# Output products of two feature blocks placed in the last steps of both mixers

## What was changed

Of the output products, those of the first 512 columns for the feature blocks 0 and 1 are made in the mixer's last seven steps, each bank as soon as its earlier reader is done (`fill`). Their high parts are made by ScalarE and their low parts by VectorE into buffers of their own in the last unit; feature blocks 2 and 3 are split in steps 4 to 6 of the drain. The output stage then splits blocks 4 to 7, then 0 and 1 (for the second columns), and starts its first half with block 2.

```diff
+                def fill(m, k):
+                    out, high, low = core.ps[:, m, :], ahead.hi[:, k], ahead.lo[:, k]
+                    pe.wait_ge(core.split.sem, core.split.at(ITEMS + k + 1))
+                    pe.wait_ge(core.lo_done.sem, core.lo_done.at(k + 1))
+                    nc.tensor.matmul(out, first_hi[:, k, m * P:(m + 1) * P], high, start=(k == 0), stop=False)
+                    nc.tensor.matmul(out, first_hi[:, k, m * P:(m + 1) * P], low, start=False, stop=False)
+                    return nc.tensor.matmul(out, first_lo[k][:, m * P:(m + 1) * P], high, start=False, stop=False)
+                def fill_both(m):
+                    fill(m, 0)
+                    fill(m, 1)
...
+                def last_fills():
+                    if SHARED:
+                        fill_both(2)
+                        pe.wait_ge(core.probs_t_dve.sem, core.probs_t_dve.at(ITEMS + 1))
+                        fill_both(5)
+                        pe.wait_ge(core.probs_t_act.sem, core.probs_t_act.at(ITEMS + 1))
+                        fill_both(6)
+                    pe.wait_ge(core.heads_out.sem, core.heads_out.at(ITEMS + 1))
+                    fill_both(7)
+                    pe.wait_ge(core.kq_hi.sem, core.kq_hi.at(made(1, ITEMS)))
+                    pe.wait_ge(core.turned_used.sem, core.turned_used.at((ITEMS if SHARED else EACH) + 1))
+                    fill(4, 0).then_inc(core.split_used.sem, 1)
+                    fill(4, 1).then_inc(core.split_used.sem, 1)
...
+                    end = t if isinstance(u, int) and u == NG * UNITS else None
...
+                    if end == 1 and not SHARED:
+                        fill(0, 1)
...
+                    if end == 4:
+                        scores_taken()
+                        if SHARED:
+                            fill(1, 0)
+                        else:
+                            queries_taken()
+                            fill(3, 0)
...
+                    if end == 5 and SHARED:
+                        fill(1, 1)
                     a = at("out")
                     if a:
+                        if end == 5 and not SHARED:
+                            fill(1, 1)
+                            fill(2, 0)
...
+                            if end == 0:
+                                pe.wait_ge(core.acc_used_act.sem, core.acc_used_act.at(ITEMS + 1))
+                                fill_both(0)
+                            if end == 3:
+                                queries_taken()
+                                fill_both(3)
...
+                    if end is not None and not SHARED:
+                        if end == 0:
+                            pe.wait_ge(core.acc_used_act.sem, core.acc_used_act.at(ITEMS + 1))
+                            fill(0, 0)
+                        if end == 4:
+                            fill(3, 1)
+                            fill(1, 0)
+                        if end == 5:
+                            fill(2, 1)
+                            pe.wait_ge(core.probs_t_dve.sem, core.probs_t_dve.at(ITEMS + 1))
+                            fill(5, 0)
+                        if end == 6:
+                            fill(5, 1)
+                            pe.wait_ge(core.probs_t_act.sem, core.probs_t_act.at(ITEMS + 1))
+                            fill_both(6)
...
+                    if end == DEPTH_ - 1:
+                        last_fills()
...
+                    if isinstance(u, int) and u == NG * UNITS - 1 and t in (1, 3):
...
+                        act.activation(first_hi[:, t // 2], columns[:, t // 2], ACT.Copy).then_inc(core.hi_done.sem, 1)
+                    if isinstance(u, int) and u == NG * UNITS and t in (4, 5):
...
+                        act.activation(t_hi[:, t - 2], columns[:, t - 2], ACT.Copy).then_inc(core.hi_done.sem, 1)
...
+                    if isinstance(u, int) and u == NG * UNITS - 1 and t in (2, 4):
...
+                        dve.tensor_tensor(first_lo[k][:], columns[:, k], first_hi[:, k].bitcast(F32), ALU.subtract).then_inc(core.lo_done.sem, 1)
+                    if isinstance(u, int) and u == NG * UNITS and t == DEPTH_ - 1:
+                        for k in range(2, 4):
+                            dve.wait_ge(core.hi_done.sem, core.hi_done.at(k + 1))
+                            dve.tensor_tensor(t_lo[:, k], columns[:, k], t_hi[:, k].bitcast(F32), ALU.subtract).then_inc(core.lo_done.sem, 1)
```

In out_and_gate (mixer_out has the same, in its own words):

```diff
+    LATER, SPLITS = (4, 5, 6, 7, 0, 1), KT + 2
...
-                sp.wait_ge(core.lo_done.sem, core.lo_done.at(KT))
+                sp.wait_ge(core.lo_done.sem, core.lo_done.at(SPLITS))
                 sp.dma_start(X[:], old).then_inc(core.ready2.sem, 16)
...
-                for k in range(KT):
+                for k in LATER:
                     act.activation(t_hi[:, k], unsplit[:, k], ACT.Copy).then_inc(core.hi_done.sem, 1)
...
-                for k in range(KT):
+                for k in range(2, KT):
                     pe.wait_ge(core.split.sem, core.split.at(k + 1))
-                    if k == 0:
-                        pe.wait_ge(core.hi_done.sem, core.hi_done.at(1))
-                        for m in range(TILES):
-                            high_products(ps[:, m, :], 0, m, True)
                     pe.wait_ge(core.lo_done.sem, core.lo_done.at(k + 1))
                     for m in range(TILES):
-                        last = product(ps[:, m, :], k, m, False, k == KT - 1) if k else low_product(ps[:, m, :], 0, m, False)
+                        last = product(ps[:, m, :], k, m, False, k == KT - 1)
```

More of the change, by code:

```diff
@@ L357, in add @@
                         dve.tensor_tensor(X[:, m, cols], core.ps[:, m, :], X[:, m, cols], ALU.add).then_inc(core.acc_used_dve.sem, 1)
-                for k in range(KT):
-                    dve.wait_ge(core.hi_done.sem, core.hi_done.at(k + 1))
+                for n, k in enumerate(LATER):
+                    dve.wait_ge(core.hi_done.sem, core.hi_done.at(n + 5))
                     dve.tensor_tensor(t_lo[:, k], unsplit[:, k], t_hi[:, k].bitcast(F32), ALU.subtract).then_inc(core.lo_done.sem, 1)
@@ L386, in _ @@
                 for c in range(CHUNKS):
-                    for k in range(KT):
+                    for k in range(0 if c else 2, KT):
                         s = k % RING
                         pe.wait_ge(core.split.sem, core.split.at(c * KT + k + 1))
-                        if c == 0 and k == 0:
-                            pe.wait_ge(core.hi_done.sem, core.hi_done.at(1))
-                            for m in range(TILES):
-                                high_products(m, 0, 0)
+                        if c and k == 0:
+                            pe.wait_ge(core.lo_done.sem, core.lo_done.at(SPLITS))
                         if c == 0:
@@ L406, in _ @@
                                     pe.wait_ge(core.n_columns_dve.sem, core.n_columns_dve.at(KT))
-                            if c or k:
-                                high_products(m, k, s)
+                            high_products(m, k, s)
                             last = nc.tensor.matmul(ps[:, m, :], plain_tokens(t_lo, k, m), weights.hi[:, s], start=False, stop=(k == KT - 1))
@@ L416, in mixer_out @@
     for c, n in ((core.raw0, 16 * CHUNKS), (core.raw1, 16 * CHUNKS), (core.split, KT * CHUNKS), (core.high, KT * CHUNKS), (core.ready2, 16),
-                 (core.split_used, (KT - 1) * CHUNKS), (core.acc, TILES * CHUNKS), (core.acc_used_dve, TILES * CHUNKS), (core.hi_done, KT),
-                 (core.lo_done, KT)):
+                 (core.split_used, (KT - 1) * CHUNKS), (core.acc, TILES * CHUNKS), (core.acc_used_dve, TILES * CHUNKS), (core.hi_done, SPLITS),
+                 (core.lo_done, SPLITS)):
         c.passed(n)
@@ L702, in passed, with mixer @@
         self.core.unit_high.passed(KT)
-def mixer(core, T, w, groups, masks, columns, unit_tiles, ahead=None, by_fours=None):
+def mixer(core, T, w, groups, masks, columns, unit_tiles, ahead, spare, by_fours=None):
     nc, (t_hi, t_lo) = core.nc, T
@@ L753, in mixer @@
         extra = core.sb(st, "sink_term", [P, 4, 2, QUAD])
+        first_hi = core.sb(st, "out_first_high", [P, 2, TILES * P], F32R)
+        first_lo = (core.sb(st, "out_first_low", [P, TILES * P], F32R), spare)
         FILLING = 6
@@ L1032, in turn, with queries_taken, scores_taken @@
                         nc.tensor.transpose(kbank, z[:, a.q, QUAD * HD:UCOLS], core.ident[:]).then_inc(core.kq_turned.sem, 1)
+                def fill(m, k):
[8 more added lines that the diff above has]
+                    fill(m, 1)
+                def queries_taken():
+                    pe.wait_ge(core.kq_out_dve.sem, core.kq_out_dve.at(ITEMS))
+                def scores_taken():
+                    pe.wait_ge(core.least.sem, core.least.at(4 * ITEMS + 4))
+                def last_fills():
[11 more added lines that the diff above has]
+                    fill(4, 1).then_inc(core.split_used.sem, 1)
                 def step(pe, at, t, i, u, more):
```

(40 more changed lines are left out.)

## What the kernel has to compute

```python
def first_block(x, ...):
    ...
            y = mixer_a(h, ...)          # y: tokens x features, gated heads
            x = x + y @ w_out_a[idx]
        ...
            y = mixer_b(h, ...)          # three dilated groups, merged
            x = x + y @ w_out_b[idx]
    return x
```

## The kernel as it stood

| what | value |
|---|---|
| median of 3 runs | 3348.26 us (3345.35 to 3348.67) |
| profiled execution | 3348.16 us, span 3346.4 us |
| PE busy | 3249.7 us (97%) |
| DVE busy | 2053.1 us (61%) |
| ACT busy | 1642.5 us (49%) |
| POOL busy | 1394.3 us (42%) |
| mean granted clock of PE | 0.991 |

### One profiled run, no edit

How to read it: one execution, slowest core, us unless ns; L and a number is a source line. 1 busy time by engine, 2 the same in 40 slices (tenths; PEclk the granted TensorE clock), 3 DMA queues, 4 the chain that set the end, 5 groups by cost and what they waited for, 6 DMA issues and landing times. The chain is left out here.

```text
span 3346.4 us, 58949 instructions
## 1 busy us (share of the span) xinstructions
PE 3249.7 (97%) x19285; PEld 2778.4 (83%) x19285; DVE 2053.1 (61%) x4209; ACT 1642.5 (49%) x3846; POOL 1394.3 (42%) x1778
## 2 busy tenths in 40 slices
PE   8999999999999989999999999999999899999999
PEld 7887788999999977779998778888887778888887
DVE  7456773455666675548887665665347866565335
ACT  3567216667667761436665643333235743333333
POOL 6465534555667754223334344443003244443000
PEclk9999999999999989999999999999999899999999
DMA  8211772111222235200001222222464112222464
GB/s 301 80 34 47 283 272 100 47 45 51 67 67 73 76 134 188 88 26 1 0 0 51 108 76 77 91 76 91 147 222 145 68 70 81 76 91 83 147 199 162
DMA packets 111991, 338.36 MB, mean 101 GB/s; under 512 B 11794, under 2 KB 40386, under 8 KB 102979
## 3 DMA queue, kind: packets, MB, share of 16 engines
q1 hardware_dynamic: 111810, 336.12, 29.0%
HBM read 274.18 MB, written 61.10 MB: 100 GB/s over the span
## 5 line engine op out<-in xcount | busy, mean ns | idle before, releaser
L2205 PE MATMUL ps<-down_high,hidden_high 128*128 128x512 f32 x688 | 268.1, 390 | 1.1 <-DVE hidden_low L2063 0.5
L2206 PE MATMUL ps<-down_low,hidden_high 128*128 128x512 f32 x688 | 267.7, 389 | 0.0
L2207 PE MATMUL ps<-down_high,hidden_low 128*128 128x512 f32 x688 | 267.7, 389 | 0.0
L2061 DVE TENSOR_TENSOR down_low<-down_raw,down_high 128x1024 fp32r<-128x1024 f32 x86 | 108.7, 1263 | 252.1 <-ACT down_high L1970 252.0
L2141 PE MATMUL ps<-columns_combined,up_high_even 128*128 128x512 f32 (+1 forms) x648 | 247.6, 382 | 12.4 <-DVE columns_combined L4250 2.7
L2143 PE MATMUL ps<-columns_combined,up_low_even 128*128 128x512 f32 (+1 forms) x648 | 246.3, 380 | 0.0
L2142 PE MATMUL ps<-columns_combined,up_high_even 128*128 128x512 f32 (+1 forms) x648 | 246.2, 380 | 0.0
L2141 PE MATMUL ps<-columns_combined,up_high_odd 128*128 128x512 f32 x616 | 239.8, 389 | 5.4 <-DVE gates L2069 5.4
L2142 PE MATMUL ps<-columns_combined,up_high_odd 128*128 128x512 f32 x616 | 239.6, 389 | 0.0
L2143 PE MATMUL ps<-columns_combined,up_low_odd 128*128 128x512 f32 x616 | 239.6, 389 | 0.0
L1151 ACT ACTIVATE masked_then_probs<-masked_then_probs,unit_rows 128x256 f32<-128x256 f32 (+1 forms) x512 | 229.1, 450 | 21.5 <-DVE sink_term L1239 20.2
(11 more groups left out here) (473 smaller groups left out, 9777.4 us busy)
## 6 DMA issues: line engine op xcount, KB each, us to landing
mod_weights<-in_w_mod SPq DMA_DIRECT2D x48, 1024.0 KB, 6.7
up_raw<-in_w_up SPq DMA_DIRECT2D x44, 1024.0 KB, 4.8
down_raw<-in_w_down SPq DMA_DIRECT2D x88, 512.0 KB, 3.6
hidden_columns<-hidden SPq DMA_DIRECT2D x44, 512.0 KB, 2.6
hidden_columns<-hidden_columns SPq DMA_DIRECT2D x88, 256.0 KB, 3.9
w_unit_raw<-in_w_in_b SPq DMA_DIRECT2D x22, 768.0 KB, 4.4
x_kept<-x SPq DMA_DIRECT2D x24, 512.0 KB, 2.8
group_rows<-unit_rows SPq DMA_DIRECT2D x64, 132.0 KB, 1.8
```

The lines of the kernel that those rows point to most:

```text
L2205: nc.tensor.matmul(out, h_hi[to][:, t], down_hi[to][:, cols], start=begin, stop=False)
L2206: nc.tensor.matmul(out, h_hi[to][:, t], down_lo[to][:, cols], start=False, stop=False)
L2207: last = nc.tensor.matmul(out, h_lo[to][:, t], down_hi[to][:, cols], start=False, stop=(end and to == self.slot(h, f, s)))
```

## Expected

In both output stages VectorE's modulation products, fed by late DMA loads behind the barrier, were taken to end last. First mixer 7 - 1.5 + 1.6 = +7 us, second 5 - 3 = +2, together +9: 3357 us, range 3344 to 3368.

## Measured

Run time stayed within half a per cent, up by 0.35%.

| | before | with the change |
|---|---|---|
| median | 3346.41 us (7 runs) | 3358.19 us (7 runs, 3355.78 to 3360.97) |
| ratio | | 1.0035, 95% interval 1.0025 to 1.0044 |
| profiled execution, span | 3348.16, 3346.4 us | 3357.44, 3355.7 us |

The account below looks back on a forecast made before the run.

Parts of the forecast that it names:

- The barrier of the first mixer moves by about 7 us: End of first mixer: ten triples behind its last product, 10 x 3 x 0.23 = 6.9 us, delay the next stage's loads.
- VectorE's chain keeps its 46.7 us, less 1.5 us for two splits fewer: First output stage: VectorE's time from barrier to first addition stays 46.7 us, less 1.5 us for two fewer splits.
- PE restarts at the slower clock, about 1.6 us: First output stage: after waiting for VectorE's addition PE may run 0.63 against 0.39 us a product, costing about 1.6 us.
- In the second mixer the barrier moves by about 5 us: Second mixer and stage: barrier about 5 us, VectorE's chain about 3 us shorter by an earlier second load: +2 us.
- The other side: Both output stages: loads and VectorE sooner, filled gaps and PE's waits come off, about 3338 us; faster by over 0.2%: 0.12.
- for which 7 us had been forecast: First mixer and its output stage: barrier 7, splits -1.5, slower clock 1.6, summed as +7 us.
- the sum: Whole kernel: +7 us from the first mixer and stage, +2 us from the second, together +9 us, 3357 us.

## Looking back

### Why the prediction was right, term by term

The main cause: in the first output stage PE is not what ends last. The loads and VectorE's modulation products start behind the barrier that ends the mixer, and PE needs VectorE's first addition before it can start the second 512 columns. The added products hold the barrier back by 7.3 us (first load of the stage at 343.90 us, 336.61 before); the chain of loads and VectorE's products keeps its length (46.83 us from the first load to the second half, 47.46 before); and PE, which had come 6.3 us earlier to the end of the first half (377.0 us against 383.25), waits 13.76 us there. When ten of the sixteen modulation products ahead of the addition were moved to the end of the stage, the changed kernel took 3344.19 us instead of 3358.19, and that wait was 0.30 us; the same move in the kernel before changed nothing (3347.85 us against 3346.7).

- *The barrier of the first mixer moves by about 7 us, since ten of sixteen triples stand behind the mixer's last product.* Right: 7.3 us. (The forecast took a product at 0.23 us and gave it as 1.99/8, which is 0.25; 0.23 is the distance between the starts of two products at the full clock.)
- *VectorE's chain keeps its 46.7 us, less 1.5 us for two splits fewer.* The chain was right, and the saving, for which no row had been given, was too large: from the first load to the second half 47.46 us became 46.83, 0.6 us less. The six splits were not shorter than the eight: they took 10.85 us (1871 ns each) where eight had taken 9.2 (1218 ns each), beside GpSimd's weight splits. But that is not why the saving failed. With the ten triples made behind the barrier six splits took 6.9 us, and the stretch was still 47.52 us, since VectorE waited 12.16 us for the weights of its seventh product (5.52 us in the whole change), with the DMA share full. Splits ahead of that wait could not shorten the chain.
- *PE restarts at the slower clock, about 1.6 us.* Right: the second half starts 6.7 us later than before, and 31 us on, at the first transposes of the normed rows that PE waits for (414.65 us before, 422.80 after), it is 8.15 us: 1.5 us more. The granted clock was 0.50 in the wait and 0.76 from 392 to 396 us.
- *In the second mixer the barrier moves by about 5 us, and an earlier load shortens VectorE's chain by about 3 us: 2 us lost.* The mechanism was right, both sizes were too small, and the difference had the other sign in the profile. The barrier was 13.8 us later, of which 8.1 came from the first mixer: 5.7 us. From barrier to addition 44.84 us became 39.31, 5.5 us less. At the last additions of this stage (1324.37 us before, 1330.69 after) the changed kernel is 6.3 us behind, so in the profile the second mixer and its stage gave back 1.8 us where 2 us lost were forecast. With only the second mixer changed the kernel took 3349.07 us, ratio 1.0007 (0.9997 to 1.0016). Its PE waited 9.0 us for the additions: most of what the filled gaps gain is given back there.
- *The other side, PE's gaps filled and followed by the loads and VectorE: about 3338 us.* It did not come, for want of its condition: loads and VectorE did not get through sooner. Even with the additions moved ahead, the kernel took 3344.19 us, partly because late gate stores then held the next mixer (4.96 us of PE's time against 1.61) and the second stage still waited 9 us.

With only the first mixer changed the kernel was 9.8 us slower (ratio 1.0029, 1.0019 to 1.0038), so nearly all of the 11.8 us hangs on that mixer, for which 7 us had been forecast.

That the sum came so close was in part luck. In the two profiled executions the difference is 9.3 us. The first mixer and its stage make 8.1 to 8.2 of it (7 forecast), the second takes 1.8 off (2 more forecast), and about 3 us come behind the second stage, in code that the change does not touch, for which nothing was forecast. The direction and the first mixer's mechanism are not luck.

The 3 us stay open. From the last additions of the second stage to the end of the span it was 2022.0 us in the kernel before and 2022.8 in the control, which has only the move of the ten modulation products. It was 2025.0 us in the whole change and 2024.2 to 2026.5 in the four other kernels with a changed mixer. Each is one execution, and single runs of the kernel before differ by 5 us (3343.36 to 3348.67). Still the five kernels lie on one side, and the 2.4 us with only the second mixer changed, not clear of no difference, may come from there and not from the mixer or its stage. Of the 3 us, 1.7 fall between 2686 us, where the changed kernel is 7.4 us behind, and 3067 us, where it is 9.1 us behind. In this part PE's granted clock is 0.94 from 2690 to 2760 us, against 1.00 before. No run was made for why.

That the early splits hold the barrier when PE does not was seen in one kernel: with the ten triples moved behind the barrier it came only 3.9 us earlier, directly behind VectorE's two splits, and the kernel took 3356.25 us.

### What to carry to other kernels

Work moved into idle gaps ahead of a block's end pays only where the gaps hold it; what spills past the last own instruction delays everything that starts behind the barrier, loads first. Before filling an engine's gaps, look at the next stage for the wait that ends last, and ask which engine's chain starts at the barrier: an engine that runs ahead of that chain only waits longer, and may come back at the lower clock. Here the order of VectorE's work in the next stage decided: with ten modulation products moved behind the additions the changed kernel won back 14.0 us and came out at 3344.19 us against 3346.7 before (ratio 0.9991, 0.9981 to 1.0000), while the same move was worth nothing without the change. And where the loads fill the DMA, work saved ahead of the wait for them is waited off: four us fewer of splits (6.9 against 10.85) brought the second half no nearer to the first load.

### What the runs showed that I had not expected

VectorE's subtraction of one feature block (128x1024, two operands in SBUF) took 1218 ns as a mean while GpSimd was idle, and 1871 ns while GpSimd split weights. Groups of VectorE, first of the whole change, 343 to 356 us, where GpSimd starts its splits at the barrier:

```profile
L3225 DVE TENSOR_TENSOR hT_lo<-mixed_columns_a,hT_hi 128x1024 fp32r<-128x1024 f32 x6 | 10.8, 1871 | 5.9 <-ACT hT_hi L3183 5.9
```

and of the kernel with the ten triples behind the barrier, where GpSimd stood idle until 356.51 us:

```profile
L3221 DVE TENSOR_TENSOR hT_lo<-mixed_columns_a,hT_hi 128x1024 fp32r<-128x1024 f32 x6 | 6.9, 1218 | 1.4 <-ACT hT_hi L3179 1.4
```

The change had freed the first slots of the weight ring before the barrier, so that GpSimd began there and not 8.7 us later (345.33 us before, with the stage's first load at 336.61). The longer splits cost the stage nothing that shows: from the first load to the second half it was 46.83 us with them and 47.52 us with the short ones. The Trainium skill, page "SBUF — State Buffer", section "SBUF: two separate sides", says that VectorE with two operands in SBUF and a GpSimd instruction that reads SBUF take a shared port pair by an exclusive lock, one blocking the other for a whole instruction. The two means above agree with it as far as they go: VectorE is slower beside GpSimd, and whether by a lock or by sharing they do not tell.
